# The order in which SBUF tensors are allocated: large tensors from byte 128 of a 256-byte line to byte 0

## The chip, the cores and the metric

One Trainium2 chip, of which the kernel uses one core. The metric is device time of one execution in microseconds (us). The kernel is written by hand, with its own order of instructions on every engine and its own semaphores: TensorE (PE in the profile, its weight loads PEld), VectorE (DVE), ScalarE (ACT), GpSimd (POOL) and SyncE (SP). All data is fp32.

## The reference

One layer of a streaming encoder, run for 1,024 prompt frames and 32 sample frames of width 1,024. A mixer (retention with 4 heads, and a short convolution) comes first and is small here; most of the work is the second half, a retrieval of single-neuron experts for each frame:

```python
def block(xb):                                  # peer(): x is norm(x)*g, PEER_TOPK = 16, 8 heads
    q = (xb @ wq).reshape(PEER_BLOCK, PEER_HEADS, 2, D_KEY_HALF)
    s1 = einsum('thd,hnd->thn', q[:, :, 0], keys1); s2 = einsum('thd,hnd->thn', q[:, :, 1], keys2)
    v1, i1 = top_k(s1, 16);  v2, i2 = top_k(s2, 16)
    top_s, sel = top_k(all sums v1 + v2, 16);  eidx = the pair's number, of 16,384 experts
    gate = softmax(top_s)
    act = gelu(einsum('td,thkd->thk', xb, u_tab[eidx]))
    return einsum('thk,thkd->td', gate * act, v_tab[eidx])
```

Each frame thus reads 8 x 16 = 128 experts, each a row of u and a row of v, 1,024 numbers a row.

## The kernel before

**Tiling.** Frames stand on the 128 partitions: eight prompt tiles of 128 frames (t = 0 to 7) and one sample tile of 32, whose 128 x 32 expert rows are spread over all partitions. A step g of the main loop serves one expert for each of 128 frames; there are TOTAL = 8 x 128 + 32 = 1,056 steps.

**One step.** The host has laid u and v side by side, so that an expert is one row of 8,192 bytes in HBM (uv). POOL issues an indirect DMA (line 985) that gathers 128 such rows, 1 MB, into slot row_of(g): one row of 8,192 bytes in each partition. DVE (line 2050, tensor_tensor_reduce) multiplies the u half with the normed frame in xn and sums it into dots. ACT applies gelu (line 1225), multiplies with the gate into weights (line 1241) and scales the v half in place (line 1245). PE (line 1625) adds the v half into expert_sum in PSUM, eight matmuls against ident_sb; when it is done the slot is free and POOL may gather into it again.

**Slots.** The ring has 7 slots of 2,048 numbers in the tensor ring; from step 616 on two more lie in w_out_sb, which the mixer no longer needs. While the gathers run, the mixer, the queries, the scores and the selections of later tiles run on the same engines between the steps, at steps set by tables of numbers; their weights come by SP's queue into stream, and into other tensors that are free at the time (turn, qkvg, conv_out, xn_in, x1 and more), in pieces of 512 to 16,384 bytes per partition (load_stream, line 809; load_pieces, line 831). In the profile q0 is POOL's queue, q1 SP's, and q10 ACT's, which at the start carries ident_sb alone (line 991).

**Where tensors lie.** Each tensor is allocated by sb(name, shape), in the order of the calls, one right behind the other: the bytes of one partition's row, rounded up to 32. In the built program the first, ring, begins at byte 16,512 of each partition, which is 64 x 256 + 128; the bytes ahead of it belong to DMA descriptors and to four constants. Everything behind ring follows from the sizes: ring 57,344 bytes, w_out_sb 16,384, keys_sb 8,192, and so on. Conv_tmp, of 3,360 bytes, is the first whose size is no multiple of 256.

The profile's names leave digits out: x is x1. The name of a DMA is target<-source.

Of the kernel before, what the change touches and what calls it, by code (L numbers as in the profile page):

```python
# [6 lines left out]
I32 = mybir.dt.int32  # L7
U32 = mybir.dt.uint32
# [4 lines left out]
P = 128  # L13
D = 1024
KC = D // P
SEQ = 1024
DEC = 32
TOK = SEQ + DEC
TILES = SEQ // P
SAMPLE = TILES  # L20
H = 4
# [5 lines left out]
TOPK = 16  # L27
STEPS = PH * TOPK
# [57 lines left out]
def rows_of(t):  # L86
    return P if t < SAMPLE else DEC
# [6 lines left out]
def width(j):  # L94
    return sum(rows_of(t) for t in GROUPS[j])
# [336 lines left out]
def layer_kernel(nc, xT, x, w_ret, w_conv, w_out, wq, keysT, uv, g_mix, g_ffn, g_fin, conv_par,  # L432
                 ret_state, cos_sin, decay_p, decay_s, edge_p, edge_s, block_decay, ident, sel, iota,
                 y, out_ret_p, out_ret_s, out_conv_p, out_conv_s):
    with ExitStack() as ctx:
        def sb(name, shape, dt=F32):
            return ctx.enter_context(nc.sbuf_tensor(name, shape, dt))
# [2 lines left out]
            return ctx.enter_context(nc.semaphore(name))  # L440

        wide = max(width(j) for j in range(len(GROUPS)))
        ring = sb("ring", [P, RING, 2 * D])
        w_out_sb = sb("w_out_sb", [P, KEPT, D])
        keys_sb = sb("keys_sb", [P, BLK, NK])
# [1 line left out]
        xn_in = sb("xn_in", [P, KC * wide])  # L447
        qkvg = sb("qkvg", [P, 3, 4 * RET])
        conv_out = sb("conv_out", [P, CH, wide])
        conv_tmp = sb("conv_tmp", [P, 2, wide + 4])  # L450
        turn = sb("turn", [P, 2 * D])
        gatedT_s = sb("gatedT_s", [P, H, DEC])
        qT = sb("qT", [P, 4 * P])
        scores = sb("scores", [P, 2, NK])
        pairs_left = sb("pairs_left", [P, 2, 2 * NK])
        top_v = sb("top_v", [P, 2, TOPK])
        top_i = sb("top_i", [P, 2, TOPK], U32)
        top_f = sb("top_f", [P, 2, TOPK])
        best_v = sb("best_v", [P, TOPK])
        best_i = sb("best_i", [P, TOPK], U32)  # L460
        half_i = sb("half_i", [P, TOPK, 2], U32)
        half_f = sb("half_f", [P, TOPK, 2])
        pick_f = sb("pick_f", [P, TOPK])
        idx = sb("idx", [P, 5, STEPS], I32)
        gate = sb("gate", [P, 5, STEPS])
        reduced = sb("reduced", [P, 2, PH])
        x1 = sb("x1", [P, 3, D])
        xn = sb("xn", [P, 2, D])
        dots = sb("dots", [P, RINGS[-1][1]])
        weights = sb("weights", [P, RINGS[-1][1]])  # L470
        g_ffn_sb = sb("g_ffn_sb", [P, D])
        g_fin_sb = sb("g_fin_sb", [P, D])
        ident_sb = sb("ident_sb", [P, P])
        iota_sb = sb("iota_sb", [P, TOPK])
        decay_p_sb = sb("decay_p_sb", [P, H, P])
        decay_s_sb = sb("decay_s_sb", [DEC, H, DEC])
        edge_p_sb = sb("edge_p_sb", [P, 2, H])
        edge_s_sb = sb("edge_s_sb", [DEC, 2, H])
        cs_sb = sb("cs_sb", [P, 2, P])
        state_p = sb("state_p", [P, H, P])  # L480
        state_s = sb("state_s", [P, H, P])
        eps_sb = sb("eps_sb", [P, 1])
        g_mix_sb = sb("g_mix_sb", [P, KC])
        spare = sb("spare", [P, 2 * P])
        par = sb("par", [P, CH, 5])
        new_tail = sb("new_tail", [P, CH, 2, 2])
        stat = sb("stat", [P, 14 + TILES + 2])

        rot = turn[:, 0:D].rearrange("p (g c) -> p g c", g=2 * H)
        swap = turn[:, D:2 * D].rearrange("p (g c) -> p g c", g=2 * H)  # L490
# [1652 lines left out]
```

## Time and profile before

| | before |
|---|---|
| median of 3 runs | 2945.75 us (2945.5 to 2946.92) |
| the profiled execution, first to last instruction (span) | 2941.5 us |
| mean granted TensorE clock | 0.846 |
| busy: PE, DVE, ACT, POOL | 2311.9, 2077.7, 1968.4, 1258.5 us |
| DMA: packets, bytes, mean rate | 182,055, 1,205.73 MB, 410 GB/s |
| of it gathered expert rows (queue q0) | 1,107.36 MB, 91.2% of the engines' time |

Of the profiled execution only the span is given; its time with what lies around the first and last instruction is not, so the span stands beside the median of the runs, 4.25 us above it. The profile's second part cuts the span into 40 slices; its DMA line is the mean busy share of 16 DMA engines in tenths, and its queue lines give the packets' own time as a share of 16 engines' time, which can pass 100% where packets of two queues overlap. The time of one packet in a stretch with one kind of packet is that share x 16 x the stretch / packets.

### The profile page before, as it was taken

Reading aid. Unit: us, or ns where it says so; the run is one execution under the profiler, and the core shown is the slowest. Engines: PE = TensorE matmul, PEld = TensorE weight load, DVE = VectorE, ACT = ScalarE, POOL = GpSimd, SP = SyncE. Lnnn points to the kernel's source line nnn. Section 1 sums busy time; section 2 is a strip of 40 time slices with the busy share of each in tenths; the row PEclk is TensorE's granted clock in tenths of the full one; section 3 lists DMA queues with packets and bytes.
Section 4 is the critical chain, followed back from the end, with each engine's and each line's share of the span. In section 5 each row is a group of like instructions: output and inputs, shape, how many; then the busy total and the mean of one; then the engine's idle time right before and its main releaser. Section 6 shows DMA issues by size and latency. Waiting matters only on the chain.

```text
span 2941.5 us, 36244 instructions
## 1 busy us (share of the span) xinstructions
PE 2311.9 (79%) x12548; PEld 1815.8 (62%) x12548; DVE 2077.7 (71%) x5143; ACT 1968.4 (67%) x3670; POOL 1258.5 (43%) x1063
## 2 busy tenths in 40 slices
PE   9988988987787777888987888778766666666777
PEld 8877777665565556665665555555655555555556
DVE  3677788675687887777666555788868787766444
ACT  2477666677676777666667676777767666767663
POOL 0233434444343444344444445334444445555653
PEclk9999999999987879999996988988767656666669
DMA  8899999999999999999999999999999999999998
GB/s 340 323 408 404 419 416 407 414 418 421 420 409 415 416 416 411 421 420 409 419 415 410 419 421 420 420 420 420 418 421 421 418 418 413 412 419 410 421 413 338
DMA packets 182055, 1205.73 MB, mean 410 GB/s; under 512 B 21744, under 2 KB 27184, under 8 KB 43504
## 3 DMA queue, kind: packets, MB, share of 16 engines
q0 software_dynamic: 152368, 1107.36, 91.2%
q1 hardware_dynamic: 29264, 95.93, 8.4%
q8 instruction: 99, 1.62, 0.2%
q14 instruction: 84, 0.69, 0.1%
q10 hardware_dynamic: 240, 0.13, 0.0%
HBM read 1198.48 MB, written 4.86 MB: 409 GB/s over the span
## 4 chain that ended last, share of the span: by engine, by line
DMA 42%; PE 22%; DVE 21%; ACT 10%; issue 4%; POOL 1%; SPq 0%; DVEq 0%; ACTq 0%; POOLq 0%
DMA ring<-in_uv,idx 38%; PE expert_sum L1625 9%; DVE ring L2050 9%; ACT ring L1245 4%; DMA w_out_sb<-in_uv,idx 4%; PE x_ps L1406 2%; PE mm L1508 2%; PE mm L1311 1%; ACT weights L1241 1%; PE x_ps L1344 1%; PE mm L1344 1%; DVE pairs_left L1855 1%; ACT L1225 1%; PE x_ps L1311 1%; PE expert_sum L1311 1%
## 5 line engine op out<-in xcount | busy, mean ns | idle before, releaser
L985 POOL DMA_INDIRECT ring<-in_uv,idx x958 | 1137.1, 1187 | 1534.0 <-PE expert_sum L1625 1328.1
L1625 PE MATMUL expert_sum<-ident_sb,ring 128*128 128x128 f32 x7472 | 1222.4, 319 | 516.6 <-ACT ring L1245 513.7
L2050 DVE CUSTOM_DVE_ANT_0 ring<-ring,xn 128x1024 f32<-128x1024 f32 x959 | 1168.1, 1222 | 616.9 <-DMA ring<-in_uv,idx 610.8
L1625 PEld LDWEIGHTS expert_sum<-ident_sb,ring 128*128 128x128 f32 x7472 | 1022.3, 165 | 782.5 <-ACT ring L1245 711.7
L1245 ACT ACTIVATE ring<-ring,weights 128x1024 f32<-128x1024 f32 x934 | 1073.0, 1149 | 30.4
L1225 ACT ACTIVATE dots<-dots 128x1 f32<-128x1 f32 x1056 | 211.4, 200 | 789.8 <-DVE dots L2050 786.9
L1241 ACT ACTIVATE weights<-dots,gate 128x1 f32<-128x1 f32 x1024 | 301.5, 294 | 38.3 <-DVE gate L1994 1.5
L1508 PE MATMUL mm<-xn_in,stream 128*128 128x416 f32 (+1 forms) x500 | 202.9, 531 | 0.0
L1625 PE MATMUL expert_sum<-ident_sb,w_out_sb 128*128 128x128 f32 x720 | 139.2, 358 | 70.0 <-ACT w_out_sb L1245 69.8
L1625 PEld LDWEIGHTS expert_sum<-ident_sb,w_out_sb 128*128 128x128 f32 x720 | 113.6, 186 | 98.7 <-ACT w_out_sb L1245 96.3
L985 POOL DMA_INDIRECT w_out_sb<-in_uv,idx x96 | 115.8, 1206 | 124.9 <-PE expert_sum L1625 110.4
L2050 DVE CUSTOM_DVE_ANT_0 w_out_sb<-w_out_sb,xn 128x1024 f32<-128x1024 f32 x97 | 118.5, 1223 | 68.3 <-DMA w_out_sb<-in_uv,idx 67.7
L1311 PE MATMUL mm<-stream,xn_in 128*128 128x256 f32 (+1 forms) x640 | 166.4, 395 | 0.0
L1311 PEld LDWEIGHTS mm<-stream,xn_in 128*128 128x128 f32 (+1 forms) x640 | 106.8, 182 | 22.4 <-issue 4.2
L1508 PEld LDWEIGHTS mm<-xn_in,stream 128*128 128x128 f32 x500 | 91.4, 204 | 40.9 <-issue 27.1
L1245 ACT ACTIVATE w_out_sb<-w_out_sb,weights 128x1024 f32<-128x1024 f32 x90 | 103.4, 1149 | 2.9
L2050 DVE DVE_READ_ACCUMULATOR2_ANT dots<- 128x1 f32 x1056 | 86.8, 82 | 0.0
L1344 PE MATMUL mm<-xn_in,stream 128*128 128x384 f32 (+1 forms) x232 | 84.3, 496 | 2.6 <-ACT conv_tmp L1028 2.3
L1225 ACT ACT_TABLE_LOAD x50 | 64.2, 1283 | 0.9
L1311 PE MATMUL x_ps<-stream,xn_in 128*128 128x256 f32 x256 | 64.0, 383 | 0.0
L1344 PE MATMUL x_ps<-xn_in,stream 128*128 128x128 f32 (+1 forms) x240 | 60.8, 400 | 0.0
L1571 PE MATMUL mm<-ring,stream 128*128 128x256 f32 x200 | 50.0, 399 | 9.3 <-ACT stream L1231 9.3
(405 smaller groups left out, 2218.3 us busy)
## 6 DMA issues: line engine op xcount, KB each, us to landing
stream<-in_wq SPq DMA_DIRECT2D x21, 1024.0 KB, 11.7
stream<-in_w_conv SPq DMA_DIRECT2D x16, 1024.0 KB, 11.3
stream<-in_w_ret SPq DMA_DIRECT2D x16, 1024.0 KB, 9.5
ring<-in_uv,idx POOLq DMA_INDIRECT x958, 13.9
ring<-in_w_ret SPq DMA_DIRECT2D x6, 1024.0 KB, 12.5
x<-in_x SPq DMA_DIRECT2D x8, 512.0 KB, 8.3
out_y<-xn SPq DMA_DIRECT2D x8, 512.0 KB, 8.2
stream<-in_w_out SPq DMA_DIRECT2D x3, 1024.0 KB, 9.7
```

Of the source, the lines that this page charges most:

```text
L985: pool.indirect_dma_start(row_of(g), None, uv, bass.IndirectOffsetOnAxis(ap=rows, axis=0)).then_inc(landed[SLOTS[g]], 16)
L1225: act.activation(d, d, ACT.Gelu_apprx_tanh).then_inc(gelu_done, 1)
L1241: act.activation(w, d, ACT.Copy, scale=gate[:, t % 5, k:k + 1]).then_inc(weighed, 1)
L1245: act.activation(v, v, ACT.Copy, scale=w).then_inc(scaled, 1)
L1311: ins = pe.matmul(bank[0:n, 0:UNIT], xnj[:, k, at:at + n], weight[k], start=(k == 0), stop=(k == KC - 1))
L1344: ins = pe.matmul(bank[:, 0:columns.stop - columns.start], weight[k], moving, start=(k == 0), stop=(k == KC - 1))
L1406: ins = pe.matmul(x1_ps[0:n, i * 512:(i + 1) * 512], lhsT, w_out_of(j, k)[:, i * 512:(i + 1) * 512], start=(k == 0), stop=(k == KC - 1))
L1508: ins = pe.matmul(query_bank(m, s), weight[s][k], xnT_of_pass(m)[:, k, :], start=(k == 0), stop=(k == KC - 1))
L1571: ins = pe.matmul(last_bank, of[0:rows, 96 - q * DEC:96 - q * DEC + P], values[0:rows, q * QW:(q + 1) * QW], start=begins and q == 0, stop ...
L1625: ins = pe.matmul(expert_sum[:, c * P:(c + 1) * P], row_of(g)[:, D + c * P:D + (c + 1) * P], ident_sb[:, :], is_transpose=True, start=Fals ...
L1855: ins = dve.match_replace(rest, values[:, 0:8], s, LOWEST)
L2050: dve.tensor_tensor_reduce(u, u, xn[:, t % 2, :], 1.0, 0.0, ALU.mult, ALU.add, dots[:, SLOTS[g]:SLOTS[g] + 1]).then_inc(dotted, 1)
```

## The change

Only the order of the calls of sb changes. Four small tensors of 384 bytes together (stat 96, g_mix_sb 32, top_v 128, top_i 128) come first, then all tensors whose rows are multiples of 256 bytes, then the others. No shape, no instruction, no wait and no line of the computation differs; the programs of all five engines hold the same instructions in the same order before and after, with other addresses. The first bytes in the two built programs, and the place within a line of 256 bytes:

| tensor | before: byte, in the line | after: byte, in the line |
|---|---|---|
| ring | 16,512, 128 | 16,896, 0 |
| w_out_sb | 73,856, 128 | 74,240, 0 |
| keys_sb, stream, xn_in, qkvg | 128 | 0 |
| conv_out (rows of 1,664 bytes: rows 0 and 2, rows 1 and 3) | 128, 0 | 0, 128 |
| turn, gatedT_s, qT, scores, pairs_left, g_ffn_sb, g_fin_sb, ident_sb | 160 | 0 |
| x1, xn, cs_sb, state_p, state_s | 32 | 0 |
| idx, gate, decay_p_sb | 224 | 0 |
| spare | 96 | 0 |
| conv_tmp (rows of 1,680 bytes) | 128 | 0 |
| stat | 0 | 128 |
| top_v, top_i | 160, 32 | 0, 128 |
| dots, weights | 32, 96 | 160, 224 |

```diff
--- before.py
+++ after.py
@@ -440,6 +440,10 @@
             return ctx.enter_context(nc.semaphore(name))
 
         wide = max(width(j) for j in range(len(GROUPS)))
+        stat = sb("stat", [P, 14 + TILES + 2])
+        g_mix_sb = sb("g_mix_sb", [P, KC])
+        top_v = sb("top_v", [P, 2, TOPK])
+        top_i = sb("top_i", [P, 2, TOPK], U32)
         ring = sb("ring", [P, RING, 2 * D])
         w_out_sb = sb("w_out_sb", [P, KEPT, D])
         keys_sb = sb("keys_sb", [P, BLK, NK])
@@ -447,44 +451,40 @@
         xn_in = sb("xn_in", [P, KC * wide])
         qkvg = sb("qkvg", [P, 3, 4 * RET])
         conv_out = sb("conv_out", [P, CH, wide])
-        conv_tmp = sb("conv_tmp", [P, 2, wide + 4])
         turn = sb("turn", [P, 2 * D])
+        x1 = sb("x1", [P, 3, D])
+        xn = sb("xn", [P, 2, D])
+        g_ffn_sb = sb("g_ffn_sb", [P, D])
+        g_fin_sb = sb("g_fin_sb", [P, D])
+        idx = sb("idx", [P, 5, STEPS], I32)
+        gate = sb("gate", [P, 5, STEPS])
         gatedT_s = sb("gatedT_s", [P, H, DEC])
         qT = sb("qT", [P, 4 * P])
         scores = sb("scores", [P, 2, NK])
         pairs_left = sb("pairs_left", [P, 2, 2 * NK])
-        top_v = sb("top_v", [P, 2, TOPK])
-        top_i = sb("top_i", [P, 2, TOPK], U32)
+        ident_sb = sb("ident_sb", [P, P])
+        decay_p_sb = sb("decay_p_sb", [P, H, P])
+        decay_s_sb = sb("decay_s_sb", [DEC, H, DEC])
+        cs_sb = sb("cs_sb", [P, 2, P])
+        state_p = sb("state_p", [P, H, P])
+        state_s = sb("state_s", [P, H, P])
+        spare = sb("spare", [P, 2 * P])
+        conv_tmp = sb("conv_tmp", [P, 2, wide + 4])
         top_f = sb("top_f", [P, 2, TOPK])
         best_v = sb("best_v", [P, TOPK])
         best_i = sb("best_i", [P, TOPK], U32)
         half_i = sb("half_i", [P, TOPK, 2], U32)
         half_f = sb("half_f", [P, TOPK, 2])
         pick_f = sb("pick_f", [P, TOPK])
-        idx = sb("idx", [P, 5, STEPS], I32)
-        gate = sb("gate", [P, 5, STEPS])
         reduced = sb("reduced", [P, 2, PH])
-        x1 = sb("x1", [P, 3, D])
-        xn = sb("xn", [P, 2, D])
         dots = sb("dots", [P, RINGS[-1][1]])
         weights = sb("weights", [P, RINGS[-1][1]])
-        g_ffn_sb = sb("g_ffn_sb", [P, D])
-        g_fin_sb = sb("g_fin_sb", [P, D])
-        ident_sb = sb("ident_sb", [P, P])
         iota_sb = sb("iota_sb", [P, TOPK])
-        decay_p_sb = sb("decay_p_sb", [P, H, P])
-        decay_s_sb = sb("decay_s_sb", [DEC, H, DEC])
         edge_p_sb = sb("edge_p_sb", [P, 2, H])
         edge_s_sb = sb("edge_s_sb", [DEC, 2, H])
-        cs_sb = sb("cs_sb", [P, 2, P])
-        state_p = sb("state_p", [P, H, P])
-        state_s = sb("state_s", [P, H, P])
         eps_sb = sb("eps_sb", [P, 1])
-        g_mix_sb = sb("g_mix_sb", [P, KC])
-        spare = sb("spare", [P, 2 * P])
         par = sb("par", [P, CH, 5])
         new_tail = sb("new_tail", [P, CH, 2, 2])
-        stat = sb("stat", [P, 14 + TILES + 2])
 
         rot = turn[:, 0:D].rearrange("p (g c) -> p g c", g=2 * H)
         swap = turn[:, D:2 * D].rearrange("p (g c) -> p g c", g=2 * H)
```

## Rows read from the trace of the kernel before

**Rows 1.** The page, 40 slices: DMA busy share in tenths.
```profile
DMA  8899999999999999999999999999999999999998
```

**Rows 2.** Stretches of 100 us: busy us of each engine, granted clock, DMA share, GB/s.
```profile
0.00:100.00 100.00, 97.18 (x560) 83.70 (x561) 41.03 (x123) 21.23 (x45) 4.29 (x8) 1.00 0.82 308
100.00:200.00 100.00, 85.53 (x654) 78.57 (x653) 72.49 (x199) 65.49 (x122) 35.04 (x33) 0.98 0.98 396
200.00:300.00 100.00, 88.02 (x531) 74.63 (x530) 75.90 (x188) 78.08 (x147) 40.54 (x37) 0.93 1.00 406
...
1400.00:1500.00 100.00, 94.44 (x521) 68.14 (x519) 67.74 (x132) 66.33 (x120) 41.21 (x36) 0.98 1.01 419
...
2000.00:2100.00 100.00, 77.65 (x416) 57.47 (x415) 85.88 (x246) 71.86 (x135) 46.75 (x38) 0.87 1.01 419
...
2400.00:2500.00 100.00, 66.15 (x319) 54.17 (x317) 77.48 (x217) 66.67 (x120) 50.15 (x40) 0.65 1.00 412
...
2700.00:2800.00 100.00, 67.64 (x320) 55.54 (x320) 49.08 (x80) 68.41 (x125) 59.95 (x40) 0.67 1.01 421
...
2900.00:3000.00 100.00, 30.73 (x127) 22.57 (x125) 18.77 (x32) 13.05 (x49) 10.09 (x10) 0.99 0.29 120
```

**Rows 3.** Waits (us in total, times, longest); gathers: count, KB, us to landing.
```profile
POOL ring L985 <- PE expert_sum L1625: 1328.1, 807, 5.3
...
DVE ring L2050 <- DMA ring<-in_uv,idx: 610.8, 489, 3.7
...
ring<-in_uv,idx POOLq DMA_INDIRECT x958, 13.9
```

**Rows 4.** Timeline of DVE near the end: start us, us, what [idle before].
```profile
2894.64 1.23 DVE L2050 CUSTOM_DVE_ANT_0 ring<-ring,xn 128x1024 f32<-128x1024 f32 x1 [1.26 <-DMA ring<-in_uv,idx]
...
2899.61 1.23 DVE L2050 CUSTOM_DVE_ANT_0 ring<-ring,xn 128x1024 f32<-128x1024 f32 x1 [1.25 <-DMA ring<-in_uv,idx]
```

**Rows 5.** DMA view, 13.6 to 14.2 us, then 2700 to 2800 us.
```profile
DMA packets 31, 0.25 MB, mean 423 GB/s; under 512 B 0, under 2 KB 0, under 8 KB 0
...
q1 hardware_dynamic: 31, 0.25, 99.8%
...
q0 software_dynamic: 5772, 42.05, 101.1%
```

**Rows 6.** Issues of three loads; DMA view 79:80.3, 2:6, 73.9:75, 72.5:73.5 us.
```profile
67.77 0.68 SPq L831 DMA_DIRECT2D xn_in<-in_w_conv  x1
78.24 0.39 SPq L831 DMA_DIRECT2D conv_out<-in_w_conv  x1
...
DMA packets 440, 0.22 MB, mean 171 GB/s; under 512 B 7, under 2 KB 440, under 8 KB 440
...
q1 hardware_dynamic: 440, 0.22, 57.1%
...
q10 hardware_dynamic: 144, 0.07, 5.7%
...
DMA packets 63, 0.03 MB, mean 28 GB/s; under 512 B 2, under 2 KB 63, under 8 KB 63
...
q1 hardware_dynamic: 63, 0.03, 9.5%
...
q1 hardware_dynamic: 495, 0.26, 102.4%
```

**Rows 7.** Groups by line, shapes apart: busy us, mean ns of one.
```profile
L2050 DVE CUSTOM_DVE_ANT_0 ring<-ring,xn 128x1024 f32<-128x1024 f32 x959 | 1168.1, 1222 | 616.9 <-DMA ring<-in_uv,idx 610.8
...
L1770 DVE TENSOR_TENSOR turn<-turn 128x1024 f32<-128x1024 f32 x8 | 9.8, 1229 | 0.3
...
L1763 DVE TENSOR_TENSOR turn<-qkvg,cs_sb 128x1024 f32<-128x1024 f32 x7 | 8.6, 1231 | 0.8 <-ACT qkvg L1039 0.8
...
L1005 ACT ACTIVATE qkvg<-x 128x1024 f32<-128x1024 f32 x4 | 4.2, 1049 | 4.0 <-DMA x<-in_x 4.0
L1005 ACT ACTIVATE qkvg<-qkvg 128x1024 f32<-128x1024 f32 x4 | 4.2, 1041 | 0.0
```

## Prediction, made before the changed kernel was run

> **What bounds the kernel now.** I read the page first, its 40 slices before its list of engines: the DMA line reads 8 or 9 tenths in every slice [rows 1]. Then the stretches of 100 us. The first is PE's (97.18 us busy, DMA 0.82), the last one drains (0.29). The 28 in between stand at a DMA share of 0.98 to 1.01, at 396 to 421 GB/s, while the busiest other engine changes from stretch to stretch and none reaches 95 us [rows 2]. So about 2,800 of 2,941.5 us last as long as the DMA engines need for their packets. The waits agree: DVE waits 610.8 us for the gathered rows. POOL waits longest, 1328.1 us, for PE to free a ring slot; but a gather takes 13.9 us from issue to landing at a pace of 2.48 us, so five or six are queued at any time and POOL's wait leaves no DMA engine without work [rows 3].
>
> What sets the pace of one gather? Near the end, with no weight loads left, the dot product that starts at 2894.64 us and the second one after it, at 2899.61 us, each follow a wait for their row: 4.97 us for two gathers, 2.48 us each [rows 4]. A gather is 128 packets of 8,192 B on 16 engines, 8 on each. In 0.6 us early in the trace 31 packets of 8,192 B, all into the ring, fill 99.8% of 16 engines: 0.998 x 16 x 600 / 31 = 309 ns each [rows 5]. Eight of them are 2.47 us, and with the small packet that signals the landing this is the whole pace. The middle of the trace is no different in kind: from 2700 to 2800 us 101.1% of the engines' time moves 42.05 MB [rows 5]. **The packet's 309 ns is therefore the only term of the time that this change could touch**, and everything turns on whether those 309 ns depend on where in SBUF the packet is written.
>
> **The change part by part.** It adds and removes no instruction, moves none on any engine, and alters no wait, size, queue or HBM address. Part one: ring and w_out_sb, into which all gathers go, move from byte 128 to byte 0 of a 256-byte line. Part two: stream, qkvg, xn_in, keys_sb and conv_out move likewise, and turn, x1, xn, g_fin_sb, idx, gate and the rest leave bytes 160, 32 or 224. Part three: small tensors (top_v, stat, weights and others) change places.
>
> Parts one and two on the DMA side. No gather of before goes to an aligned place, so the price must be bounded by near rows. Conv_out is the one target of before that lies on both kinds of places: its rows are 1,664 B, so rows 0 and 2 begin at byte 128 and rows 1 and 3 at byte 0 of a line. A load of 512-byte pieces into all four rows is issued at 78.24 us, and from 79 to 80.3 us only its packets run: 440, of which 7 are the tiny ones that signal a landing (8 ns, the pace of 2.48 us less eight packets), take 57.1% of the engines: (0.571 x 16 x 1300 - 56) / 433 = 27.3 ns each, half of them aligned [rows 6]. Two loads of the same 512 B pieces have no aligned packet. Ident_sb (byte 160) came by ACT's queue alone, from 2 to 6 us: (0.057 x 16 x 4000 - 128) / 128 = 27.5 ns. The end of a load into xn_in (byte 128; issued at 67.77 us), from 73.9 to 75 us: (0.095 x 16 x 1100 - 16) / 61 = 27.1 ns [rows 6].
>
> Bounds from these. From 309 ns for 8,192 B and 27.3 ns for 512 B a packet costs 36.7 ns per 1,000 B and a constant of 8.5 ns. What a shifted start costs once per packet can hide only in that constant; all of it gone would be 8 x 8.5 = 68 ns of 2.48 us, 2.7% of 2,800 us, 77 us: the far end, 2869. Nearer to nothing: half a line saved (128 B at 309 ns per 8,192 B is 4.8 ns) gives 8 x 4.8 = 39 ns per gather, 1.56%, 44 us. One 32-byte step saved (1.2 ns) gives 9.7 ns per gather, 0.39%, 11 us. At the other end a loss: an aligned packet covers no more lines than a shifted one, so the packet gives no reason for one, and I bound it by what full engines add in the row below, 33 - 27 = 6 ns: 8 x 6 = 48 ns per gather, 1.9%, 54 us, the other far end, 3000. I take zero, the row on conv_out: were an aligned packet 4.8 ns cheaper, its mean would be 2.4 ns under that of ident_sb and xn_in, at about 24.9 ns, and it stands between them.
>
> One row speaks the other way: from 72.5 to 73.5 us 495 packets, the same xn_in load in its thick, fill 102.4% of the engines: 1.024 x 16 x 1000 / 495 = 33 ns each [rows 6]. Its engines are never idle and conv_out's are; a packet that queues is counted longer, and the same load is back at 27.1 ns when it thins out. I read it as load, not place. It is the ground of a rival below.
>
> One rule of the Trainium skill speaks for a gain. Its page "DMA: Bandwidth & Descriptors", section "How a descriptor splits into AXI transactions", says that a descriptor which does not start on a 256-byte boundary begins with a transaction from the boundary below it, and that the unused bytes still cost 32-byte beats. The skill states it of reads; here the reads (HBM rows of 8,192 B) are aligned already and only the writes are shifted. By that rule applied to the writes the time would be that of the first rival, 2902; by the row on conv_out it is unchanged.
>
> The engines' side of parts one to three. The dot product (ring at byte 128, xn at byte 32) takes 1222 ns for 1,024 elements. A sum with both inputs in turn (both at byte 160) takes 1229, a product of qkvg and cs_sb (128 and 32) 1231. ACT takes 1049 ns from x1 (byte 32) and 1041 from qkvg (byte 128) [rows 7]. Different starts, one duration within 1%, so I cost the engines at zero. The cover if that is wrong: DVE is busy 85.88 of 100 us in its fullest stretch [rows 2], with 38 gathers and so 38 dot products there; each could grow by 14.1 / 38 = 0.37 us before DVE replaces the DMA. The small tensors serve instructions of 128x1 whose time does not hang on 100 bytes of distance; zero.
>
> Sum: 0 us against the span of 2941.5 us. The median of the runs, 2945.75 us, lies 4.25 us above the span, for what surrounds the first and last instruction; that stays. Forecast 2945.5 us, with 0.15% either way (2941 to 2950) for its own range.
>
> **The rivals.** First, *a shifted write costs its half line*: 4.8 ns per large packet, 44 us over the 2,800 us, 2902 us. For it: the constant of 8.5 ns has room, the DMA bound would pass all of it on, and DVE at 86 of 100 us can follow a pace 1.6% faster; xn_in's 33 ns under load. Against it: conv_out's 27.3 ns beside 27.1 and 27.5. Second, *one 32-byte step* or a slightly lower load on the write side: 11 us, 2935 us. For it: between 200 and 300 us the DMA moves 406 GB/s at full share, less than the 421 of the quiet stretch [rows 2], so something beside bytes costs up to 3%; against it: the weight loads of that stretch are cut into smaller packets, whose constants explain a slower rate. Third, *slower, by DVE*: after the change ring and xn begin at the same byte of a line, and if the two inputs of one instruction then hinder each other, the dot product grows. It decides nothing up to 0.37 us. At half as much again (0.61 us) ten stretches of 77.48 to 85.88 us of DVE (mean 82) [rows 2] would each need 82 + 37 x 0.61 = 104.5 us, 45 us in all, 2990 us. Against it: the sum with both inputs at byte 160, 1229 ns. Fourth, *it does not do what it says*: if the alignment that counts were one that ring had already (128 bytes or less), nothing changes for the gathers; the time is the forecast's.
>
> **How the numbers follow.** No change 0.71 (the fourth rival's 0.15 among it, since it gives the same time). A gain of about a step, 2935 us: 0.12. The half line, 2902 us: 0.10. Slower, by DVE or by something in the write side that I do not see: 0.07. So faster by over 0.2% 0.22, within 0.2% 0.71, slower 0.07; 0.2%, 6 us, is about what a measurement of this kernel tells from no change. The range holds the forecast, the step and a small loss, and leaves out the half line and the large losses, some 0.15: 2929 to 2954.
>
> **What would show it.** In the changed profile the dot products near the end should still start 2.48 us apart, and the quiet stretch should move 421 GB/s. The half line would show as 2.44 us and 427 GB/s, with landing times shorter in proportion and the DMA still full. The DVE rival would show as a dot product over 1.22 us, and matter only if DVE's busy time neared 100 us in a stretch while the DMA share fell below 1. I am wrong if the quiet stretch moves at another rate, for then the 309 ns do depend on the place.

## The result and the profile after

| | before | after |
|---|---|---|
| median | 2945.62 us (2945.37 to 2946.92) | 2910.38 us (2907.71 to 2919.05) |
| span of the profiled execution | 2941.5 us | 2917.2 us |
| ratio | | 0.9886, 95% interval 0.9872 to 0.99 |

The change makes the kernel 35 us faster, 1.14%, where no difference was forecast, and the time lies outside the range of 2929 to 2954. The profiled execution after took 2919.05 us, the longest of its four; a disturbed stretch in it is pointed out below and carries no part of the argument.

The same stretches of 100 us as in [rows 2], and the disturbed one; columns as there (busy us of PE, PEld, DVE, ACT, POOL, granted clock, DMA share, GB/s):

```profile
200.00:300.00 100.00, 86.83 (x524) 73.32 (x523) 76.39 (x192) 77.66 (x146) 41.21 (x37) 0.95 0.99 401
1400.00:1500.00 100.00, 92.74 (x503) 66.31 (x501) 70.95 (x138) 66.84 (x122) 40.29 (x37) 0.98 1.01 420
2000.00:2100.00 100.00, 76.11 (x416) 57.70 (x416) 89.20 (x260) 73.19 (x139) 43.46 (x38) 0.87 1.01 426
2550.00:2620.00 70.00, 48.27 (x202) 38.51 (x202) 47.46 (x121) 41.93 (x76) 28.09 (x26) 0.52 1.01 388
2700.00:2800.00 100.00, 71.07 (x328) 56.68 (x327) 50.17 (x82) 67.47 (x123) 59.23 (x41) 0.64 1.01 427
```

The DMA share is 1.01 as before, so the DMA engines still set the pace, but a full engine now moves more: 427 GB/s from 2700 to 2800 us where it moved 421, 426 from 2000 to 2100 us where it moved 419. Where weight loads run beside the gathers a single stretch says less: 401 GB/s against 406 from 200 to 300 us, 420 against 419 from 1400 to 1500 us. From 2550 to 2620 us stands the disturbance, 388 GB/s.

The queue of the gathers in the quiet stretch (packets, MB, share of 16 engines), to be held against the last line of [rows 5]:

```profile
q0 software_dynamic: 5851, 42.63, 101.0%
```

101.0% of the engines' time now moves 42.63 MB where 101.1% moved 42.05: 1.4% more bytes for the same busy time. The dot products near the end (start us, us, what):

```profile
2873.21 1.23 DVE L2050 CUSTOM_DVE_ANT_0 ring<-ring,xn 128x1024 f32<-128x1024 f32 x1 [1.22 <-DMA ring<-in_uv,idx]
...
2878.13 1.23 DVE L2050 CUSTOM_DVE_ANT_0 ring<-ring,xn 128x1024 f32<-128x1024 f32 x1 [1.21 <-DMA ring<-in_uv,idx]
```

There is one more between these two, so a gather takes (2878.13 - 2873.21) / 2 = 2.46 us; [rows 4] had 2.48. The engines themselves are unchanged (mean ns of one after the bar, compare [rows 7]), and they wait a little less (compare [rows 3]):

```profile
L2050 DVE CUSTOM_DVE_ANT_0 ring<-ring,xn 128x1024 f32<-128x1024 f32 x959 | 1167.3, 1222 | 585.0 <-DMA ring<-in_uv,idx 579.0
...
L1770 DVE TENSOR_TENSOR turn<-turn 128x1024 f32<-128x1024 f32 x8 | 9.8, 1229 | 0.3
...
L1763 DVE TENSOR_TENSOR turn<-qkvg,cs_sb 128x1024 f32<-128x1024 f32 x7 | 8.6, 1223 | 0.8 <-ACT qkvg L1039 0.8
```

```profile
POOL ring L985 <- PE expert_sum L1625: 1310.0, 799, 6.1
...
DVE ring L2050 <- DMA ring<-in_uv,idx: 579.0, 476, 3.7
```

Last, the load into xn_in that [rows 6] showed in its thick, now aligned, in 1 us of it:

```profile
DMA packets 644, 0.34 MB, mean 335 GB/s; under 512 B 9, under 2 KB 644, under 8 KB 644
...
q1 hardware_dynamic: 644, 0.34, 110.0%
```

644 packets in 1 us where 495 fitted before, and (1.10 x 16 x 1000 - 72) / 635 = 27.6 ns each, not 33, with the DMA engines as full as then. Both means hold a few packets of 1,024 B; by their records the 512-byte packets alone took 33.0 ns before and 27.0 ns, each of the 615, after. This is the row that the prediction had read as load.

### The profile page after: what moved, and what is told of

It is laid out like the page before. It is cut to its first block, busy times and chain, and to the rows that moved or that the text cites. A ratio compares the mean times of both kernels' runs of the same rounds, so it can differ in the third digit from the quotient of the medians.

```text
span 2917.2 us, 36244 instructions
## 1 busy us (share of the span) xinstructions
PE 2299.1 (79%) x12548; PEld 1809.3 (62%) x12548; DVE 2076.1 (71%) x5143; ACT 1966.3 (67%) x3670; POOL 1241.0 (43%) x1063
## 4 chain that ended last, share of the span: by engine, by line
DMA 40%; DVE 23%; PE 23%; ACT 10%; issue 4%; POOL 1%; SPq 0%; DVEq 0%; ACTq 0%; POOLq 0%
DMA ring<-in_uv,idx 36%; DVE ring L2050 10%; PE expert_sum L1625 9%; ACT ring L1245 4%; DMA w_out_sb<-in_uv,idx 3%; PE x_ps L1406 3%; PE mm L1508 2%; ACT weights L1241 1%; PE mm L1311 1%; PE x_ps L1311 1%; DVE pairs_left L1855 1%; PE mm L1571 1%; PE mm L1344 1%; PE x_ps L1344 1%; ACT L1225 1%
## 5 line engine op out<-in xcount | busy, mean ns | idle before, releaser
L985 POOL DMA_INDIRECT ring<-in_uv,idx x958 | 1123.4, 1173 | 1521.8 <-PE expert_sum L1625 1310.0
L2050 DVE CUSTOM_DVE_ANT_0 ring<-ring,xn 128x1024 f32<-128x1024 f32 x959 | 1167.3, 1222 | 585.0 <-DMA ring<-in_uv,idx 579.0
L1245 ACT ACTIVATE ring<-ring,weights 128x1024 f32<-128x1024 f32 x934 | 1073.0, 1149 | 30.4
L2050 DVE CUSTOM_DVE_ANT_0 w_out_sb<-w_out_sb,xn 128x1024 f32<-128x1024 f32 x97 | 118.4, 1222 | 64.2 <-DMA w_out_sb<-in_uv,idx 63.5
L1406 PE MATMUL x_ps<-w_out_sb,qkvg 128*128 128x512 f32 x112 | 57.8, 642 | 0.0
```

The lines of the kernel that those rows point to most:

```text
L985: pool.indirect_dma_start(row_of(g), None, uv, bass.IndirectOffsetOnAxis(ap=rows, axis=0)).then_inc(landed[SLOTS[g]], 16)
L1245: act.activation(v, v, ACT.Copy, scale=w).then_inc(scaled, 1)
L1406: ins = pe.matmul(x1_ps[0:n, i * 512:(i + 1) * 512], lhsT, w_out_of(j, k)[:, i * 512:(i + 1) * 512], start=(k == 0), stop=(k == KC - 1))
L2050: dve.tensor_tensor_reduce(u, u, xn[:, t % 2, :], 1.0, 0.0, ALU.mult, ALU.add, dots[:, SLOTS[g]:SLOTS[g] + 1]).then_inc(dotted, 1)
```

## The experiments

Two theories were set against each other. A: a packet pays for the place in SBUF that it starts at, and the gathers carry nearly all of it. B: the gain comes from elsewhere, from the weight loads or from the engines' own operands, all of which came to byte 0 as well. Within A, three forms: the bytes ahead of the start cost beats (A1), one more line of 256 bytes is touched wherever the start is (A2), cut pieces of 64 bytes cost (A3). The first seven kernels that follow differ from the changed one in the order of the calls of sb alone. The kernel before was run again beside them: 2946.13 us beside the two of the first two parts and those at bytes 32 and 224, 2945.8 us beside the other three. Each profile line below is the stretch from 2100 to 2200 us, with hardly any load but the gathers (columns as above); first the kernel before with 421 GB/s, then the changed one with 427:

```profile
2100.00:2200.00 100.00, 67.35 (x338) 56.19 (x336) 73.69 (x189) 68.80 (x128) 48.49 (x40) 0.67 1.01 421
2100.00:2200.00 100.00, 65.06 (x344) 54.56 (x344) 75.01 (x192) 71.42 (x129) 45.59 (x41) 0.70 1.01 427
```

**Gather targets alone aligned.**

```diff
  # stat, g_mix_sb, top_v, top_i, then:
  ring, w_out_sb                     # byte 0
+ top_f                              # 128 bytes: all that follows is off the line again
+ keys_sb, stream, ... in the order of the kernel before
```

> Only ring and w_out_sb, the targets of the gathers, begin at byte 0 of a 256-byte line; all other large tensors stand off it, most at byte 128, 160 or 32 as in the kernel before. Theory A (it is the place that a gather writes to): nearly all of the gain, 2908 to 2914 us, and gathered packets that last 309 ns but for a few. Theory B (the weight loads and the engines' own operands, once they are on the line): no gain, 2942 to 2946 us, with the spread of 311 to 321 ns of the gathered packets still there.

Measured: 2912.99 us, ratio to before 0.9887 (0.987 to 0.9903).

```profile
2100.00:2200.00 100.00, 64.71 (x338) 54.32 (x336) 73.97 (x187) 71.47 (x130) 46.54 (x41) 0.69 1.01 427
```

**All but the gather targets aligned.**

```diff
  # stat, g_mix_sb, top_v, then:
- top_i
  ring, w_out_sb                     # byte 128
+ top_i
  keys_sb, stream, ...               # byte 0, as in the changed kernel
```

> The mirror of the first: ring and w_out_sb at byte 128, all other large tensors at byte 0 as in the changed kernel. Theory A: 2940 to 2946 us, the gathered packets spread as before. Theory B: 2908 to 2914 us.

Measured: 2941.68 us, ratio to before 0.9982 (0.9972 to 0.9991).

```profile
2100.00:2200.00 100.00, 68.17 (x323) 56.58 (x322) 74.01 (x186) 68.35 (x125) 48.33 (x41) 0.63 1.01 421
```

Theory A holds and B falls: aligning the gather targets alone gives 33 of the 35 us, aligning everything else gives 4. Those 4 us are weight loads (they have the same cost, below) or other tensors; the two kernels do not part them.

**Gather targets at byte 32, at byte 224, at byte 64.** The small tensors ahead of ring are chosen so that it begins there; everything behind w_out_sb stays at byte 0.

```diff
- stat, g_mix_sb, top_v, top_i, ring, w_out_sb
+ g_mix_sb, top_v, ring, w_out_sb, top_i, stat                  # byte 32
+ stat, ring, w_out_sb, top_v, top_i, g_mix_sb                  # byte 224
+ stat, g_mix_sb, dots, ring, w_out_sb, top_v, weights          # byte 64
```

> As the changed kernel, but ring and w_out_sb at byte 32 of a line. Theory A1 (the bytes ahead of the start, up to the line, cost beats): a quarter of the 35 us of byte 128, so about 9 us over the changed kernel, 2919 us. Theory A2 (one more line touched per packet, wherever the start): the whole 35 us, 2945 us. Theory A3 (pieces of 64 bytes count, which byte 128 keeps whole and byte 32 cuts): more than byte 128, 2960 us or more. Theory B: 2910 us.

Measured: 2950.43 us, ratio to before 1.0014 (1.0005 to 1.0024).

```profile
2100.00:2200.00 100.00, 67.59 (x332) 55.65 (x332) 73.48 (x189) 69.03 (x128) 51.16 (x40) 0.66 1.01 419
```

> As the changed kernel, but ring and w_out_sb at byte 224 of a line. Theory A1 (the bytes ahead of the start cost beats): seven quarters of 35 us, 61 us over the changed kernel, 2971 us. Theory A2 (one more line per packet): 2945 us, the same as at byte 32. Theory A3 (cut pieces of 64 bytes): the same as at byte 32, 2960 us or more. Theory B: 2910 us.

Measured: 2950.92 us, ratio to before 1.0016 (1.0007 to 1.0026).

```profile
2100.00:2200.00 100.00, 63.19 (x336) 52.02 (x336) 75.79 (x193) 69.69 (x130) 49.15 (x40) 0.73 1.01 419
```

> As the changed kernel, but ring and w_out_sb at byte 64 of a line. Byte 128 took 2942 us, bytes 32 and 224 took 2950 to 2951. If the 9 us between them are for cut pieces of 64 bytes: 2942 us here. If they are for pieces of 128 bytes: 2950 us. If the cost grew with the bytes ahead of the start: under 2930 us.

Measured: 2941.27 us, ratio to before 0.9988 (0.9978 to 0.9998).

```profile
2100.00:2200.00 100.00, 67.52 (x321) 55.79 (x322) 73.96 (x186) 68.26 (x125) 49.12 (x40) 0.65 1.01 420
```

A1 falls: byte 224 costs what byte 32 costs, and byte 64 what byte 128 costs. A2 carries the bulk: one price wherever the start is, 31 us over the changed kernel at bytes 64 and 128. Bytes 32 and 224, which are no multiples of 64, cost 9 us more; that is the sign of A3, but not its size, which had been put at 2960 us or more. Bytes 96 and 160 were not tried, so it is not shown that the multiple of 64 is what parts the two pairs. Nor do these runs part a packet that touches one line more from one that pays a fixed price for any start off the line.

**Longer lines than 256 bytes?** In the changed kernel ring happens to lie on a multiple of 512 bytes. Here it lies on byte 256 of 512 in one kernel, on a multiple of 4,096 in the other.

```diff
- stat, g_mix_sb, top_v, top_i, ring, w_out_sb
+ stat, g_mix_sb, top_v, top_i, half_i, half_f, ring, w_out_sb        # 256 of 512
+ stat, g_mix_sb, top_v, top_i, cs_sb, state_p, gatedT_s, ring, w_out_sb   # 5 x 4,096
```

> As the changed kernel, but ring and w_out_sb begin at byte 256 of a 512-byte line (in the changed kernel at byte 0 of one). Theory A2 with lines of 256 bytes: 2908 to 2913 us. With lines of 512 bytes: 2942 us.

Measured: 2912.61 us, ratio to before 0.9887 (0.9871 to 0.9904).

```profile
2100.00:2200.00 100.00, 67.00 (x341) 56.11 (x342) 73.46 (x184) 71.40 (x130) 49.19 (x40) 0.67 1.01 426
```

> As the changed kernel, but ring and w_out_sb begin on a multiple of 4,096 bytes. If 256 bytes are all that counts: 2908 to 2913 us. If longer lines count too (512 to 4,096): another few us less, 2900 us or below.

Measured: 2912.56 us, ratio to before 0.9887 (0.987 to 0.9903).

```profile
2100.00:2200.00 100.00, 67.68 (x341) 57.40 (x341) 75.27 (x191) 71.48 (x130) 48.51 (x41) 0.67 1.01 426
```

A multiple of 256 bytes is enough; nothing longer is worth anything here. No order tried beats the changed kernel.

**Gathers with nothing beside them.** This separates the DMA path (F) from a collision with the engines' traffic in SBUF (E). It is one execution, whose phases are compared with each other.

```python
for i in range(60):                                   # per place in SBUF
    pool.wait_ge(landed[i % 7], ...)                  # the slot's last load
    pool.indirect_dma_start(slot(place, i % 7), None, uv, IndirectOffsetOnAxis(ap=idx[:, i:i + 1], axis=0))
```

> None of the layer is computed: only gathers of 1 MB from the same HBM table, 60 in a row for each place in SBUF, seven slots, each reused when its last load has landed; the outputs are filled with zeros. Phases in order: target at byte 0, 128, 32, 64, 192, 224, 256 of a 512-byte line with every engine idle; 60 plain loads of SP's queue at byte 0, then 128; then gathers at byte 128 with DVE, with ACT, with PE, with all three at work on other tensors, and at byte 0 with all three. Theory F (the loss is inside the DMA path: one more line per packet): off the line each phase is slower by 1.2 to 1.7% with the engines idle already (0 and 256: 427 GB/s, 2.457 us a gather; 128 and 64 and 192: 421 GB/s, 2.49 us; 32 and 224: 419 GB/s, 2.50 us), and the engines change nothing. Theory E (shifted writes collide with the engines' reads and writes of SBUF): all phases with idle engines go at 427 GB/s, and only the phases at byte 128 beside engines fall to 421.

Inner parts of the fourteen phases, in the order just given (busy us of PE, PEld, DVE, ACT, POOL, granted clock, DMA share, GB/s):

```profile
40.00:150.00 110.00, 0.00 (x0) 0.00 (x0) 0.00 (x0) 0.00 (x0) 41.83 (x45) 1.00 1.01 427
180.00:305.00 125.00, 0.00 (x0) 0.00 (x0) 0.00 (x0) 0.00 (x0) 47.34 (x51) 1.00 1.01 422
335.00:460.00 125.00, 0.00 (x0) 0.00 (x0) 0.00 (x0) 0.00 (x0) 46.82 (x50) 1.00 1.01 421
490.00:610.00 120.00, 0.00 (x0) 0.00 (x0) 0.00 (x0) 0.00 (x0) 45.27 (x49) 1.00 1.01 422
645.00:765.00 120.00, 0.00 (x0) 0.00 (x0) 0.00 (x0) 0.00 (x0) 45.45 (x49) 1.00 1.01 422
800.00:920.00 120.00, 0.00 (x0) 0.00 (x0) 0.00 (x0) 0.00 (x0) 44.96 (x48) 1.00 1.01 421
950.00:1070.00 120.00, 0.00 (x0) 0.00 (x0) 0.00 (x0) 0.00 (x0) 46.16 (x50) 1.00 1.01 427
1105.00:1225.00 120.00, 0.00 (x0) 0.00 (x0) 0.00 (x0) 0.00 (x0) 0.00 (x0) 1.00 1.01 427
1255.00:1375.00 120.00, 0.00 (x0) 0.00 (x0) 0.00 (x0) 0.00 (x0) 0.00 (x0) 1.00 1.01 422
1410.00:1530.00 120.00, 0.00 (x0) 0.00 (x0) 116.72 (x189) 0.00 (x0) 70.11 (x48) 1.00 1.01 422
1570.00:1690.00 120.00, 0.00 (x0) 0.00 (x0) 0.00 (x0) 116.63 (x103) 44.95 (x48) 1.00 1.01 422
1720.00:1840.00 120.00, 42.01 (x385) 41.77 (x383) 0.00 (x0) 0.00 (x0) 44.96 (x48) 0.69 1.01 422
1880.00:2000.00 120.00, 36.46 (x335) 36.22 (x332) 116.60 (x190) 116.66 (x103) 65.66 (x49) 0.66 1.01 421
2030.00:2150.00 120.00, 42.76 (x392) 42.52 (x390) 116.75 (x189) 116.69 (x102) 67.95 (x50) 0.69 1.01 427
```

Theory F holds and E falls. With every engine idle but POOL, which issues the gathers, the rate is 427 GB/s at bytes 0 and 256, 422 at 128, 64 and 192, 421 at 32 and 224 (in the kernel 419 at the last two). SP's plain loads show the same 427 and 422, so it is not the gather or its queue. DVE, ACT and PE at work change nothing, alone or together: 421 to 422 at byte 128, 427 at byte 0.

**By packet size, and the other way.** One execution again, with SP alone at work.

```python
sp.dma_start(at.rearrange("p (k n) -> p k n", k=k), rows.rearrange("(p k) n -> p k n", k=k))   # packets of 4 n bytes
sp.dma_start(y[s * P:(s + 1) * P, :], at[:, 0:D])                                               # stores, 4,096 bytes
```

> None of the layer is computed and no engine but SP works; the outputs hold zeros or whatever was loaded. 60 loads of 1 MB by SP's queue for each of: packets of 8,192, 4,096, 2,048 and 1,024 bytes, each at byte 0 and at byte 128 of a line; then 60 stores of 512 KB in packets of 4,096 bytes from byte 0, 128 and 32. Gathers of 8,192 B lost 37 ns of 2.46 us at byte 128, 4.6 ns a packet. Theory P (the loss is paid once per packet, for one more line): 1.5% at 8,192 B, about 2.9% at 4,096 (159 ns), 5.5% at 2,048 (84 ns), 10% at 1,024 (46 ns). Theory R (the loss goes with the bytes): 1.5% at each size. For the stores: if the loss is on the side of SBUF whichever way the bytes go, about 2.9% at byte 128 and more at 32; if it is for writes into SBUF alone, none.

Inner parts of the eleven phases in order (busy us of DVE and POOL, granted clock, DMA share, GB/s):

```profile
20.00:150.00 130.00, 0.00 (x0) 0.00 (x0) 1.00 1.01 428
170.00:300.00 130.00, 0.00 (x0) 0.00 (x0) 1.00 1.01 422
320.00:450.00 130.00, 0.00 (x0) 0.00 (x0) 1.00 1.03 421
475.00:610.00 135.00, 0.00 (x0) 0.00 (x0) 1.00 1.03 410
635.00:770.00 135.00, 0.00 (x0) 0.00 (x0) 1.00 1.05 409
790.00:930.00 140.00, 0.00 (x0) 0.00 (x0) 1.00 1.05 387
960.00:1100.00 140.00, 0.00 (x0) 0.00 (x0) 1.00 1.09 386
1130.00:1280.00 150.00, 0.00 (x0) 0.00 (x0) 1.00 1.10 348
1300.00:1365.00 65.00, 0.00 (x0) 0.00 (x0) 1.00 1.03 420
1380.00:1445.00 65.00, 0.00 (x0) 0.00 (x0) 1.00 1.02 405
1460.00:1525.00 65.00, 0.00 (x0) 0.00 (x0) 1.00 1.02 405
```

| packet, way | GB/s at byte 0 | at byte 128 | more time | more time per packet |
|---|---|---|---|---|
| 8,192 B, load | 428 | 422 | 1.4% | 4.4 ns |
| 4,096 B, load | 421 | 410 | 2.7% | 4.2 ns |
| 2,048 B, load | 409 | 387 | 5.7% | 4.6 ns |
| 1,024 B, load | 386 | 348 | 10.9% | 4.6 ns |
| 4,096 B, store | 420 | 405 | 3.7% | 5.8 ns |

The loss per packet is 16 x bytes / GB/s at byte 128 less the same at byte 0. Theory P holds: the loss is paid once per packet whatever its size, 4.2 to 4.6 ns on loads. The stores lose as well, so it belongs to the side of SBUF, whichever way the bytes go. They lose more than was expected at byte 128 (3.7%, not 2.9%), and no more at byte 32, where more was expected: 405 GB/s at both.

**How a packet's record shows it.** Counted from the DMA packet records of the traces (gathered packets of 8,192 B):

```
kernel                         at most 309 ns   most frequent ns   time over 309 ns, packets under 325 ns, / 16 engines
before (byte 128)                  39%          309, 314, 312       30.4 us
after (byte 0)                     96%          309                  0.2 us
gather targets alone aligned       98%          309                  0.3 us
all but them aligned (byte 128)    45%          309, 312, 314       26.4 us
byte 32                            25%          313, 309, 320       36.3 us
byte 224                           24%          313, 309, 320       37.3 us
byte 64                            27%          312, 309, 319       29.8 us
```

But for one packet in a thousand (307 ns) the shortest is 309 ns in each, aligned or not. The loss stands in a spread of 2 to 12 ns that 59% of the packets of before have and hardly one after has: 30.4 us, most of the 35 us gained.

The loss needs more than full engines: it sets in late. In the run by packet size, the second phase (8,192 B at byte 128) starts anew near 155 us. Its queue from 162 to 170 us and from 175 to 183 us:

```profile
q1 hardware_dynamic: 462, 3.39, 100.6%
...
q1 hardware_dynamic: 459, 3.37, 101.0%
```

The engines are full in both, but a packet takes (1.006 x 16 x 8000 - 48 x 8) / 414 = 310.1 ns in the first and 313.6 ns in the second; 95% of the records are at 309 ns or less in the first and 29% from 175 to 300 us. Every load phase off the line in the last two runs goes the same way, with the loss some 7 us behind the start at 1,024 B and 10 to 20 us at 8,192 B; the stores pay from their start on. Why it sets in late was not tried and stays open.

## Why the prediction was wrong, point by point

- **What bounds the kernel: right.** 1.4% more bytes in the quiet stretch became 1.14% of the whole time; nothing was lost to another engine, and DVE reached 89.20 us of 100 in its fullest stretch without stopping the DMA.
- **The term that failed: "I take zero, the row on conv_out".** The packet's price off the line is 4.4 ns, 8 x 4.4 = 35 ns a gather, and 1,056 x 35 ns = 37 us; measured 35 us. The rows on conv_out and on the end of the xn_in load came from stretches in which the DMA engines had idle time (57.1% and 9.5% busy). The row on ident_sb came from the first 6 us, in which ACT's queue was not alone: its 5.7% ran beside 84.8% of SP's queue, and no loss had set in so early. All three gave the packet's shortest time, some 27 ns, and that time does not depend on the place. The question was about engines that had long been full.
- **The 309 ns were not the price of the quiet stretch.** The 31 packets of [rows 5] lay at byte 128 on full engines and took 309 ns each, but at 13.6 us, before the loss had set in. The line of the quiet stretch beside them gives (1.011 x 16 x 100,000 - 639 x 8) / 5133 = 314 ns, and the same line after the change (1.010 x 16 x 100,000 - 647 x 8) / 5204 = 309.5 ns. So the loss stood in the prediction's own rows, and "the middle of the trace is no different in kind" passed over it. That eight times 309 ns came so near the pace of 2.48 us was luck, since the records of packets overlap a little (101.0% with one queue at work): after the change eight records of 309 ns are still 2.47 us, and a gather with its signal takes 2.46.
- **The row that was read away.** xn_in's 33 ns under full engines was put down to load. After the change the same load, on engines as full and with more packets per us, takes 27.6 ns, so a queue does not make a packet count longer here. The 6 ns that I used as the far end of a loss were the loss of the kernel before. It should have been weighed against conv_out's row by the state of the engines, which both rows give.
- **The first rival, half a line, 2902 us with a chance of 0.10,** was nearest: its 4.8 ns stand against 4.4 measured, and the quiet stretch shows its 427 GB/s and 2.46 us (it named 2.44). Its mechanism is not right, and that its size fits is the luck of byte 128. The bytes ahead of the start do not count, since byte 224 is no dearer than byte 32 (2950.92 and 2950.43 us) and byte 64 no cheaper than byte 128 (2941.27 and 2941.68 us). The Trainium skill, page "DMA: Bandwidth & Descriptors", section "How a descriptor splits into AXI transactions", had led to it: it lets a descriptor that starts off a 256-byte boundary begin with a transaction from the boundary below, so that 8,192 B need one transaction more by its account, and a price paid once per packet agrees with that; it also lets the unused bytes cost beats, so that the price would grow with the offset, which the runs do not show. It speaks of reads, and the runs show the loss on both ways.
- **The second rival,** one 32-byte step, 2935 us, fell: nothing lies at 11 us.
- **The third, slower by DVE,** fell: with ring and xn both at byte 0 the dot product takes 1222 ns as before. The engines' side at zero was right.
- **The fourth, that ring's alignment was enough already,** fell: byte 128 keeps pieces of 64 and 128 bytes whole and still costs 31 us.
- **The 4.25 us between span and median** were not what surrounds the instructions. In the later runs an execution takes 1.8 us more than its span (2919.05 and 2917.2), so the profiled execution of before was, by the same 1.8 us, some 2 us faster than the median. It moves nothing here.
- **The range** left out the half line, at 0.10 by the conv_out row; with that row read for what it was, the half line would have been the likeliest gain and the range would have reached 2902.

## What to carry to other kernels

When the DMA engines stay full, let every SBUF tensor that a DMA reads or writes begin on a multiple of 256 bytes, and its rows too: a load's packet that starts elsewhere pays some 4.5 ns, 1.4% at 8 KB packets and 11% at 1 KB, a store's 5.8 ns at 4 KB. Find out where the first tensor lies, since what is allocated ahead of it (here 128 bytes of constants) shifts all that follow; reordering the calls costs nothing. And to price a DMA effect from a trace, take rows from stretches in which the DMA share is 1 and has been for some 20 us: a packet's time on half-idle engines, or on engines that have just filled, says nothing of its time in the long run. A row from the long stretch itself, time over packets, is the safest, and here it was at hand.

## What the runs showed of the hardware that was not expected

- A start off the 256-byte line costs once per packet and not per byte ahead of the start, on loads and stores, with the compute engines idle too (loads 427 against 422 GB/s, stores 420 against 405). At bytes 32 and 224 it costs a further 9 us in this kernel (2950 against 2941 us).
- The packet's shortest record, 309 ns for 8,192 B, is the same on and off the line. The loss shows as a spread of the records under full engines, and on loads of 8,192 B only some 10 to 20 us after a phase has begun (95%, then 29% of the records at 309 ns or less).
- Once aligned, nearly all packets take exactly 309 ns, but whole stretches run slower together: from 2550 to 2620 us of the profiled execution after at 388 GB/s. The run at byte 256 of 512 has such a stretch at almost the same place (2545 to 2600 us), the one on a multiple of 4,096 has not. What starts and ends such a stretch was not tried and stays open.
